# Moving GpSimd's low parts and pooling sums to VectorE, and query norms from rows to scalars

## What was changed

GpSimd keeps the copies of its own columns and the window sums of blocks 0 to 2; VectorE makes the window sums of blocks 3 to 7 and all low parts of weights, those of the kinds that GpSimd had at the end of its work for a job. Queries are no longer multiplied by a row of inverse norms in each of 12 jobs: they are written with the gain alone, the sums of squares are gathered as columns (one column for each block of 128 queries and head), one square root and one reciprocal serve all, and the scalars multiply the scores in the pass that takes the mask off, which is now three instructions, one for each group. In the attention steps the scores of step s go ahead of the values of step s - 1, on both TensorE and VectorE. The 31 copies are issued in jobs 5 to 42 in place of jobs 5 to 65.

```diff
@@ -208,7 +206,8 @@
         kss, krs = (sb(n, [P, 3, 2]) for n in ("kss", "krs"))
-        rsq = sb("rsq", [P, 2, CW])
+        rq = sb("rq", [P, 3 * GROUPS * HEADS])
+        qs = sb("qs", [P, 3, GROUPS * HEADS])
         tiny = sb("tiny", [P, 64])
@@ -307,9 +307,6 @@
         order_of_split = {n: i for i, n in enumerate(split_order)}
-
-        lo_by = {n: "pool" if u["kind"] in LO_POOL else "dve" for n, u in enumerate(UNITS)}
-        lo_count = {n: sum(lo_by[m] == lo_by[n] for m in split_order[:i + 1]) for n, i in order_of_split.items()}
         LAST_U = JOBS[jobs_of("U")[-1]]["unit"]
@@ -324,7 +321,7 @@
         PRE_ORDER = tuple(range(PRE))
-        POOL_WINDOWS = PRE_ORDER + (3, 4, 5, 6, 7)
+        POOL_WINDOWS = PRE_ORDER
         POOL_LOWS = ()
@@ -472,7 +469,7 @@
 
-                COPY_FROM, COPY_TO = 5, Q0 - 3
+                COPY_FROM, COPY_TO = 5, V0_LAST + 7
                 copies = 0
@@ -616,20 +613,12 @@
 
-                def weights_lo(n):
-                    pool.wait_ge(w_hi, order_of_split[n] + 1)
-                    nc.gpsimd.tensor_tensor(slot_of(wL, n), slot_of(w_raw, n), f32(slot_of(wH, n)), ALU.subtract).then_inc(w_lo_pool, 1)
-
                 own_columns()
...
                     nc.gpsimd.tensor_tensor(means_of(hH, k), means_of(means_raw, k), f32(means_of(hL, k)), ALU.subtract).then_inc(mx_lo_pool, 1)
-                for n in range(len(JOBS)):
-                    for u in splits_at.get(n, ()):
-                        if lo_by[u] == "pool":
-                            weights_lo(u)
 
@@ -716,13 +705,6 @@
                         h_highs(*PARTS_AT[n])
-                    if n - 1 in QJ:
-
-                        i = QJ[n - 1]
-                        act.wait_ge(q_sum, i + 1)
-                        if i >= 2:
-                            act.wait_ge(dve_freed, freed_count[n - 3])
-                        nc.scalar.activation(rsq[:, i % 2, :], bank(7)[:, 0:CW], ACT.Sqrt, bias=roots[:, 1:2]).then_inc(q_ms, 1)
                     if n in KJ:
@@ -748,7 +730,8 @@
                             act.wait_ge(q_sum, i - 1)
-                        nc.scalar.activation(sq[:, i % 2, :], bank(n % 3)[:, 0:CW], ACT.Square).then_inc(q_sq, 1)
+                        nc.scalar.activation(sq[:, i % 2, 0:OWN].rearrange("p (b j m) -> p b j m", m=QUAD, j=CLASSES), by_residue(bank(n % 3)),
+                                             ACT.Square).then_inc(q_sq, 1)
                     elif kind in ("U", "ZB", "ZA", "GA", "GB"):
@@ -773,6 +756,9 @@
                         keys_out(n - 2)
+                    if n == ZB0:
+                        act.wait_ge(q_sum, len(QJ) + 1)
+                        nc.scalar.activation(rq[:, :], bank(7)[:, 0:3 * GROUPS * HEADS], ACT.Sqrt, bias=roots[:, 1:2]).then_inc(q_ms, 1)
                     if n - TURN in KJ:
@@ -977,22 +963,31 @@
 
-                def query_inverse(n):
+                def query_evac(n):
+
                     i = QJ[n]
-                    dve.wait_ge(q_ms, i + 1)
-                    nc.vector.reciprocal(rsq[:, i % 2, :], rsq[:, i % 2, :]).then_inc(q_rs, 1)
-
-                def query_norm(n):
-
-                    i = QJ[n]
-                    dve.wait_ge(q_rs, i + 1)
+                    dve.wait_ge(q_sq, i + 1)
                     g = JOBS[n]["f"] // HEADS
-                    src, gain, power = bank(n % 3)[:, 0:CW], vec[:, 40 + g:41 + g], rsq[:, i % 2, :]
-                    nc.vector.scalar_tensor_tensor(QT[:, i, OWN:], src[:, OWN:], gain, power[:, OWN:], ALU.mult, ALU.mult)
-                    for b in range(2):
-                        done = nc.vector.scalar_tensor_tensor(QT[:, i, b * P:(b + 1) * P].rearrange("p (j m) -> p j m", m=QUAD), by_residue(src)[:, b], gain,
-                                                              by_residue(power)[:, b], ALU.mult, ALU.mult)
-                    done.then_inc(dve_freed, 1)
+                    src = bank(n % 3)[:, 0:CW]
+                    nc.vector.tensor_copy(qs[:, 0, i:i + 1], src[:, OWN:OWN + 1])
+                    nc.vector.tensor_scalar(QT[:, i, 0:OWN].rearrange("p (b j m) -> p b j m", m=QUAD, j=CLASSES), by_residue(src), vec[:, 40 + g:41 + g], None,
+                                            ALU.mult).then_inc(dve_freed, 1)
+
+                def query_sample():
+
+                    dve.wait_ge(dve_freed, freed_count[last_of("Q")])
+                    nc.vector.tensor_tensor(qs[:, 1, :], qs[:, 0, :], qs[:, 0, :], ALU.mult).then_inc(qs_sq, 1)
+                    by_group = lambda ap: ap.rearrange("p (g h) -> p g h", g=GROUPS)
+                    nc.vector.tensor_tensor(by_group(qs[:, 2, :]), by_group(qs[:, 0, :]), vec[:, 40:40 + GROUPS].unsqueeze(2).to_broadcast([P, GROUPS, HEADS]),
+                                            ALU.mult).then_inc(qs_ready, 1)
+
+                def query_roots():
+
+                    dve.wait_ge(q_ms, 1)
+                    nc.vector.reciprocal(rq[:, :], rq[:, :]).then_inc(q_rs, 1)
+                    dve.wait_ge(q_rs, 1)
+                    dve.wait_ge(qs_ready, 1)
+                    nc.vector.tensor_tensor(qs[:, 2, :], qs[:, 2, :], rq[:, 2 * GROUPS * HEADS:], ALU.mult).then_inc(qs_ready, 1)
 
@@ -1056,10 +1051,12 @@
                         dve.wait_ge(gate_ready, 1)
-                    nc.vector.tensor_tensor_reduce(sm[:, s % 2, :], all_scores, mask[:, step_of(s)[1], :], 1.0, -3e38, ALU.subtract, ALU.max,
-                                                   mx[:, s % 2:s % 2 + 1]).then_inc(s_masked, 1)
+                    for g, (a, b) in enumerate(((0, KEYS0), (KEYS0, KEYS0 + 2 * P), (KEYS0 + 2 * P, KEYS))):
+                        done = nc.vector.tensor_tensor_reduce(sm[:, s % 2, a:b], all_scores[:, a:b], mask[:, step_of(s)[1], a:b], rq[:, GROUPS * s + g:GROUPS * s + g + 1],
+                                                              -3e38, ALU.subtract, ALU.max, mx[:, s % 2, g:g + 1])
+                    done.then_inc(s_masked, 1)
                     dve.wait_ge(s_masked, s + 1)
-                    nc.vector.tensor_scalar(nm[:, s % 2:s % 2 + 1], mx[:, s % 2:s % 2 + 1], -1.0, None, ALU.mult).then_inc(max_neg, 1)
+                    nc.vector.tensor_reduce(nm[:, s % 2:s % 2 + 1], mx[:, s % 2, :], AX.X, ALU.max, negate=True).then_inc(max_neg, 1)
 
@@ -1183,14 +1180,16 @@
                     for u in splits_at.get(n, ()):
-                        if lo_by[u] == "dve":
+                        if UNITS[u]["kind"] in "KVU":
                             weights_lo(u)
...
                         key_norm(n - 1)
-                    if n - 2 in QJ:
-                        query_norm(n - 2)
                     if n - 1 in QJ:
-                        query_inverse(n - 1)
+                        query_evac(n - 1)
+                    if n == ZB0:
+                        query_sample()
+                    if n == ZB0 + 1:
+                        query_roots()
                     if n - 1 in SQUARE_AT:
@@ -1222,10 +1221,10 @@
                         s, odd = divmod(h, 2)
+                        if not odd and s < STEPS:
+                            mask_max(s)
                         if not odd and 0 <= s - 1 < STEPS:
                             output(s - 1)
-                        if not odd and s < STEPS:
-                            mask_max(s)
                         if odd and s < STEPS:
@@ -1257,6 +1256,9 @@
                         result(n)
+                    for u in splits_at.get(n, ()):
+                        if UNITS[u]["kind"] not in "KVU":
+                            weights_lo(u)
 
@@ -1335,7 +1337,7 @@
                     kind, u = j["kind"], j["unit"]
-                    pe.wait_ge(w_lo_pool if lo_by[u] == "pool" else w_lo, lo_count[u])
+                    pe.wait_ge(w_lo, order_of_split[u] + 1)
                     if n >= 3:
@@ -1386,11 +1388,16 @@
                     pe.wait_ge(q_sq, i + 1)
-                    if i:
-                        pe.wait_ge(q_ms, i)
-                    else:
+                    if i == 0:
                         pe.wait_ge(urows_ready, 1)
-                    nc.tensor.matmul(bank(7)[:, 0:CW], ones[:, :], sq[:, i % 2, :], start=True, stop=True).then_inc(q_sum, 1)
+                    g, h = divmod(JOBS[n]["f"], HEADS)
+                    for b in range(2):
+                        at = GROUPS * (2 * h + b) + g
+                        last = nc.tensor.matmul(bank(7)[:, at:at + 1], sq[:, i % 2, b * P:(b + 1) * P], ones[:, 0:1], start=True, stop=True)
+                    last.then_inc(q_sum, 1)
+                    if n == last_of("Q"):
+                        pe.wait_ge(qs_sq, 1)
+                        nc.tensor.matmul(bank(7)[:, 2 * GROUPS * HEADS:3 * GROUPS * HEADS], ones[:, :], qs[:, 1, :], start=True, stop=True).then_inc(q_sum, 1)
 
@@ -1407,7 +1414,7 @@
                         pe.wait_ge(smix_ready, 1)
-                        pe.wait_ge(q_ms, len(QJ))
+                        pe.wait_ge(q_ms, 1)
                     else:
```

(16 more changed lines are left out.)

## What the kernel has to compute

```python
h = rms_norm(x, norm_g) * (1 + scale) + shift
q, k, v, z_a, u_b, z_b, g_a, g_b = split(h @ w_in)
q = rms_norm(q.reshape(heads), q_gain) * HEAD_DIM ** -0.5      # over each head's 128 numbers
k = rms_norm(k.reshape(heads), k_gain)
a = combine(softmax(q_g @ k_g.T) @ v_g for g in ((128, 1), (512, 4), (2048, 16)))  # (window, dilation)
p = ((mean of u_b over the last 2, 4, 8, 16 positions) - u_b) @ w_pool + b_pool, scaled
m = sigmoid(g_a) * ((a * silu(z_a)) @ w_a_out) + sigmoid(g_b) * ((p * silu(z_b)) @ w_b_out)
y = x + gate * (m @ w_out)
# also returned: the k and v rows that stay in the caches, and the sample caches moved up by one row
```

## Where the time went without the edit

| | before |
|---|---|
| median of 3 runs | 522.17 us (519.57 to 530.46) |
| the profiled execution | 524.14 us |
| its span, slowest core | 522.3 us (511.4 to 522.3 over the cores) |
| TensorE matmuls busy | 463.5 us, 89% |
| VectorE busy | 284.3 us, 54% |
| ScalarE busy | 221.4 us, 42% |
| GpSimd busy | 175.6 us, 34% |
| mean granted TensorE clock of that core | 0.957 of full |

### One profiled run, no edit

The page is one execution under the profiler, slowest core; times in us unless marked ns, Lnnn a source line. Parts: engine busy times, 40 slices in busy tenths (PEclk is TensorE's granted clock), DMA queues, the critical chain, the costliest instruction groups (busy, mean ns, idle before and its releaser), DMA issues.

```text
span 522.3 us, 9314 instructions; the slowest of 8 cores (511.4 to 522.3 us)
## 1 busy us (share of the span) xinstructions
PE 463.5 (89%) x3791; PEld 420.1 (80%) x3791; DVE 284.3 (54%) x465; ACT 221.4 (42%) x456; POOL 175.6 (34%) x150
## 2 busy tenths in 40 slices
PE   0648799997999979999789998899999999998797
PEld 0226699997989868888778997799888888898797
DVE  0474793847640797575421046785455564747821
ACT  2234564552641345445332343345654433753320
POOL 0000000072098799930000483567000000086770
PEclk9959799998999989999979998899999999999989
DMA  7999945213551443446615993754532442355531
GB/s 193 324 327 259 302 134 225 80 55 118 153 168 55 155 134 128 145 155 184 196 51 186 233 292 102 229 200 156 170 122 82 144 161 94 109 173 191 162 113 50
DMA packets 28794, 85.03 MB, mean 163 GB/s; under 512 B 3328, under 2 KB 13368, under 8 KB 26976
## 3 DMA queue, kind: packets, MB, share of 16 engines
q1 hardware_dynamic: 23568, 79.72, 48.6%
q10 hardware_dynamic: 5184, 4.72, 2.7%
HBM read 78.58 MB, written 16.87 MB: 183 GB/s over the span
## 4 chain that ended last, share of the span: by engine, by line
PE 66%; DMA 14%; DVE 9%; issue 4%; ACT 3%; POOL 2%; SPq 1%; ACTq 0%; DVEq 0%
PE ps L1269 18%; PE ps L1271 17%; PE ps L1270 17%; DMA x_raw<-in_xc 5%; DMA ada_in<-in_ada 4%; DMA w_raw<-in_ws 4%; DVE means_raw L1019 2%; PE ps L1469 2%; POOL wL L621 2%; PE ps L1317 2%; DMA out_kv<-kst 2%; PE ps L1431 2%; PE ps L1451 1%; DVE xsq L1156 1%; DVE xsq L861 1%
## 5 line engine op out<-in xcount | busy, mean ns | idle before, releaser
L621 POOL TENSOR_TENSOR wL<-w_raw,wH 128x1024 fp32r<-128x1024 f32 x36 | 86.9, 2427 | 195.1 <-ACT wH L690 195.1
L1269 PE MATMUL ps<-clsH,wH 128*128 128x258 f32 x288 | 86.5, 301 | 5.1 <-DVE QT L993 4.7
L690 ACT ACTIVATE wH<-w_raw 128x1024 fp32r<-128x1024 f32 (+1 forms) x68 | 81.1, 1203 | 21.1 <-DMA w_raw<-in_ws 21.1
L929 DVE TENSOR_TENSOR wL<-w_raw,wH 128x1024 fp32r<-128x1024 f32 (+1 forms) x32 | 53.4, 1675 | 67.3 <-ACT wH L690 67.3
L1269 PE MATMUL ps<-wH,hH 128*128 128x256 f32 x288 | 86.5, 300 | 3.2 <-DVE kst L977 2.0
L1270 PE MATMUL ps<-wH,hL 128*128 128x256 f32 x288 | 83.3, 289 | 0.0
L1271 PE MATMUL ps<-wL,hH 128*128 128x256 f32 x288 | 83.2, 289 | 0.0
L1271 PE MATMUL ps<-clsL,wH 128*128 128x258 f32 x288 | 82.9, 288 | 0.0
L1270 PE MATMUL ps<-clsH,wL 128*128 128x258 f32 x288 | 82.9, 288 | 0.0
L1269 PE MATMUL ps<-wH,clsH 128*128 128x256 f32 x224 | 66.6, 297 | 3.7 <-DVE kst L977 3.7
L1270 PE MATMUL ps<-wH,clsL 128*128 128x256 f32 x224 | 64.5, 288 | 0.0
(11 more groups left out here) (217 smaller groups left out, 908.8 us busy)
## 6 DMA issues: line engine op xcount, KB each, us to landing
w_raw<-in_ws SPq DMA_DIRECT2D x56, 512.0 KB, 4.1
w_raw<-in_ws SPq DMA_DIRECT2D x12, 1024.0 KB, 6.6
ada_in<-in_ada SPq DMA_DIRECT2D x8, 1024.0 KB, 15.3
out_skv<-in_state SPq DMA_DIRECT2D x22, 340.0 KB, 5.6
x_raw<-in_xc SPq DMA_DIRECT2D x3, 1536.0 KB, 21.3
V<-in_gada SPq DMA_DIRECT2D x8, 512.0 KB, 6.0
out_kv<-kst ACTq DMA_DIRECT2D x22, 128.0 KB, 2.9
out_skv<-in_state SPq DMA_DIRECT2D x8, 344.0 KB, 4.7
```

Of the source, the lines that this page charges most:

```text
L621: nc.gpsimd.tensor_tensor(slot_of(wL, n), slot_of(w_raw, n), f32(slot_of(wH, n)), ALU.subtract).then_inc(w_lo_pool, 1)
L690: nc.scalar.activation(slot_of(wH, n), slot_of(w_raw, n), ACT.Copy).then_inc(w_hi, 1)
L929: nc.vector.tensor_tensor(slot_of(wL, n), slot_of(w_raw, n), f32(slot_of(wH, n)), ALU.subtract).then_inc(w_lo, 1)
L1269: nc.tensor.matmul(out, sH, mvH, start=(i == 0), stop=False)
```

## Forecast, written ahead of the run

TensorE was taken to bound the kernel where fed, with gains only where it idled or ran at a lower clock. Terms 3.5 + 4 + 6 - 1 = 12.5 us off gave 509.7 us; predicted 509.5 us, range 501 to 519.

## Measured

Run time went down by 2.5%.

The changed kernel takes 507.69 us (median of 4 runs, 506.46 to 514.46) against 520.87 us for the kernel before on the same chip (median of 4, 519.08 to 530.46). The ratio is 0.9753 with a 95% interval of 0.9708 to 0.9798: about 12.9 us, or 2.5%, faster. The ratio leaves out the executions in which the cores of one die had a lower granted clock and took some per cent longer, which the medians include. The profiled execution took 506.93 us, its slowest core has a span of 505.1 us.

What follows compares the result with a forecast made beforehand.

Steps and rivals of the forecast that it cites:

- the query jobs give 6 us back: Query jobs, 300 to 355 us: reciprocals, two of three scaling passes and GpSimd's work go, 6 us back of 8.1 lost.
- the copies give 4 us back: At 235 to 270 us: copies end before ScalarE's wait for a store of keys, 4 us back of 8.9 lost.
- 3.5 us come back around 170 to 200 us: Key norms at 170 to 200 us: GpSimd falls silent beside VectorE, 3.5 us back of 5.9 lost.
- the YA and YB jobs gain nothing: YA and YB jobs: VectorE takes GpSimd's low parts at 1220 ns each, already busy 19.08 of 25 us, 0 gained.
- the attention steps move nothing: From 368 to 456 us: TensorE busy for all 88.00 us, so new step order and split mask pass move nothing.
- the early copies cost 1 us in the first jobs: First jobs: copies issued earlier may cost 1 us.
- a single, crowded queue: Most job groups: low parts behind VectorE's norms or sums stall TensorE, about 526 us; slower by over 2% had 0.04.

## Looking back

### Why the prediction was right in its sum, and where it missed

The prediction was 509.5 us (its sum gives 509.7), with 0.58 on faster by over 2%; measured were 507.69 us and a ratio of 0.9753. The main cause of the gain is the shorter chain of the query norms: with the norms alone put back as rows the kernel took 513.86 us (ratio 0.9898) and its query stage (12 query jobs and two ZB jobs) 57.9 us against 49.3. Two others come behind it: no GpSimd work beside VectorE's in the last jobs (56.8 against 51.9 us with the low parts put back on GpSimd), and the copies out of the way of the key stores (112.0 against 107.4 us for the keys and values of groups 1 and 2 with the copies spread as before). By the ratios the query norms, the early copies, the low parts on VectorE and the window sums on VectorE are worth 7.5, 3.6, 2.4 and 0 us, 13.5 us in all, close to the 12.9 measured; each of these is uncertain by some 3 us, so that the first alone is well clear of noise, and the other two rest on their stages. That the forecast came so near is partly luck: in the stage means the last jobs gave 4.5 us more than forecast, the copies and the query stage 1.4 us more, the window sums 1.9 us less, and the first jobs cost 1.5 us more. And these means add up to 15.2 us over all cores, of which the slowest core kept 12.9.

- That the query jobs give 6 us back held: 6.8 us. One reason given for it did not, that GpSimd falls silent: with its low parts put back they took 49.1 us, and with the scalars alone made in the kernel before, GpSimd still busy, 49.5 us. The row of inverse norms, 1763 ns of reciprocal and three scaling passes in front of each PSUM bank's release, was the whole of it: TensorE's wait for scaled queries, 4.7 us on the core profiled before, is gone after the change.
- That the copies give 4 us back held: 4.6 us, and it is the wait for the store of keys that went (TensorE's wait for ScalarE's rows: 5.4 us before, 2.0 us after, 5.0 us with the copies late again).
- That 3.5 us come back around 170 to 200 us because GpSimd falls silent there was too much. The whole stage of groups 1 and 2 gained 6.3 us, 4.6 of them the copies'. With the window sums put back on GpSimd it was longer by 1.6 us, and the kernel's time did not move. The mean instructions did get faster (those from `pre_rows` 1307 to 622 ns, all 32 of them 30.1 to 18.5 us), but the five blocks of sums cost VectorE 24.8 us, 5.0 us a block where 3.5 us had been estimated.
- That the YA and YB jobs gain nothing, with no term for the Y jobs, was the step that failed: from the first YA job to the end the kernel gained 4.5 us. The prediction added 1220 ns for each low part to an engine busy for 19.08 of 25 us and put at nothing what stops with the move. One thing that stops is TensorE's wait for GpSimd's own low parts of 2427 ns in the YA and YB jobs, in the mean over the cores 1.6 us before the change and 0.1 us after it. The other is that VectorE's sums and differences are slow beside GpSimd: TensorE's wait for the last of them, in the first Y job, fell from 2.8 to 1.4 us; it lay in the stretch that the prediction read, 475 to 500 us, and made 2.8 of its 3.8 us of idle time. How the rest of the 4.5 us divides is open. With the low parts put back on GpSimd a sum of 258 elements with both inputs in SBUF took 1375 ns, in the changed kernel 428 ns; sixteen such sums and differences on the core profiled before held 18.2 us (9.3 + 8.9), and 6.8 us after. With useless GpSimd multiplications added to the changed kernel as the weights of these jobs are rounded, the last stage took 65.0 us and the kernel 521.79 us, the gain gone; there VectorE's low parts got longer too (1840 in place of 1218 ns).
- That the attention steps move nothing (98.4 and 98.7 us) was right only as a sum. The scalars cost 2.4 us there when made alone (100.8 us), since the mask pass in three instructions takes 1711 ns in place of 1225. With all parts of the change it was given back, by the scores in front of the values or by the later place of VectorE's low parts for GA and GB; no run parts the two. A full TensorE was taken as proof of slack in the chain beside it; a mask pass longer by 0.49 us in each of eight steps made the step 0.3 us longer (2.4 / 8).
- That the early copies cost 1 us in the first jobs: the five profiles with early copies have a mean of 133.9 us in the first stage (132.7 to 135.7), the three with late ones 133.0 (132.8 to 133.1). That agrees, but their scatter is as large as the difference. On the one chip with both kinds the stage took 132.8 us with late copies and 132.7 to 133.3 us with early ones, in the two other pairs of profiles it took 1.8 and 2.5 us more with early copies.

The loss was foreseen as a VectorE that becomes a single, crowded queue. It did not come: in the YA and YB jobs of the changed kernel VectorE was busy for 21.38 of 24 us, and TensorE stood still for 0.7 us. With the useless GpSimd multiplications added VectorE was busy for 30.92 of 31.60 us there, and TensorE stood still for 6.8 us.

### What to carry to other kernels

Before work is moved from GpSimd to VectorE, look for VectorE's operations of one shape at two durations: if those with two SBUF inputs are slow only beside GpSimd, the move pays back part of its own price. A norm that multiplies a row before a product can be a scalar after it, which takes it off the path that frees a PSUM bank; then price the place where the scalar is applied, as here the mask pass, which cost 2.4 us until the order of the work around it was changed too. Bulk copies belong in a stretch in which no small store or load has a waiter, and the whole change should be tested part by part, since here the query scalars alone gave a ratio of 0.9960: they shortened the query stage by 6.6 us and lost 2.4 us of it in the attention steps.

### What the runs showed of the hardware

VectorE's instructions with two SBUF inputs are held up by GpSimd's: 428 ns in the changed kernel against 1375 ns with the low parts put back on GpSimd for 258 elements, 1218 against 1840 ns for 1024 beside useless GpSimd multiplications, and on four partitions as well (a product of 4 x 256 elements in the query jobs took 2211 ns before the change and 401 ns after it); with one input in PSUM, 415 to 421 ns in every run. The Trainium skill (SBUF — State Buffer, Who interferes with whom) has the port pair that the two engines share as an exclusive lock, and a VectorE instruction with two SBUF inputs as contending with a GpSimd instruction that reads SBUF. By that rule, the traces agree. Beside shorter GpSimd instructions (1459 in place of 2480 ns) the same sums of 258 elements took 668 in place of 1375 ns in the mean, and over all cores 816 in place of 2172 ns at most.

Copies from DRAM to DRAM slow other transfers enough to stop TensorE. In the changed kernel a load of 1 MB of weights, issued between 136 and 150 us, landed after 9.8 us on core 5, with five pieces of the copies issued in the same time; before the change it took 7.5 us there, with three. TensorE waited 3.3 us for it, and 1.0 us before. With the copies alone put back late no such load took over 7.3 us, and TensorE waited for 0.8 us at most; the three other runs on that chip, with early copies, had such loads of up to 9.8 us and waits of up to 3.8 us. Core 5 after the change, the stretch from 150 us, and the wait from 138 to 156 us:

```profile
150.00:155.00 5.00, 3.52 (x25) 2.54 (x26) 0.00 (x0) 1.92 (x2) 4.69 (x6) 0.69 0.82 238
```

```profile
PE ps L1319 <- DMA w_raw<-in_ws: 3.3, 1, 3.3
```

The granted clock of these 5 us is 0.69, a mix of full and half (2.4 and 1.2 GHz), behind 3.3 us of standing still. Between 140 and 158 us a stretch at half clock begins on 16 of the 40 core traces with early copies and on none of the 24 with late copies.

A third clock appeared. On one chip, in all four profiles, the granted clock was 0.81 for some 9 to 22 us around the first YA and YB jobs, with TensorE busy throughout, and in one of them in the query jobs as well; the profiles on the other chips do not show it. Core 2 of the changed kernel with the window sums put back on GpSimd:

```profile
460.00:465.00 5.00, 5.00 (x40) 5.00 (x39) 4.39 (x10) 1.36 (x2) 0.00 (x0) 0.81 0.60 231
```

The YA and YB jobs took 24.4 to 24.7 us there in the three runs with GpSimd silent in them, 23.5 us in the changed kernel's own profile; so stage lengths of different chips are compared with that in mind. The Trainium skill (TensorE: Matmul & The Clock Gate, Part 1) names a level of 13/16 for a die whose cores run dense products; 13/16 is 0.8125, and by that rule, the trace agrees in the level. The Trainium skill has this level held while the load lasts; here it went after 9 to 22 us, and on this core TensorE then ran at 1.00, busy for 23.70 of the 25 us from 475 us.
